# Hybrid layers: twelve column units in the 512-column form, pooling by its band, pool unit in the accumulator banks

**Profiler page.** The page is one execution under the profiler, slowest core; times in us unless marked ns, Lnnn a source line. Parts: engine busy times, 40 slices in busy tenths (PEclk is TensorE's granted clock), DMA queues, the critical chain, the costliest instruction groups (busy, mean ns, idle before and its releaser), DMA issues.

```text
span 2428.2 us, 32677 instructions
## 1 busy us (share of the span) xinstructions
PE 2360.7 (97%) x13244; PEld 2029.9 (84%) x13244; DVE 1568.8 (65%) x1671; ACT 1150.7 (47%) x1232; POOL 148.8 (6%) x193
## 2 busy tenths in 40 slices
PE   7999999989999899999999999999999899999998
PEld 6787888968888688887778888999888798998887
DVE  7666656986567665686575566755655567466555
ACT  5445444344446554454454455533544455334444
POOL 0000190500000000000000000000000000000000
PEclk9999999999999999999999999999999999999999
DMA  6454655224543354534545544435454554444543
GB/s 264 181 185 154 242 204 196 105 80 180 205 182 139 137 190 189 225 139 188 193 163 194 194 173 172 167 153 209 161 193 172 188 192 168 159 179 169 199 170 132
DMA packets 69952, 429.84 MB, mean 177 GB/s; under 512 B 11009, under 2 KB 11297, under 8 KB 24017
## 3 DMA queue, kind: packets, MB, share of 16 engines
q1 hardware_dynamic: 58752, 399.78, 43.0%
q0 software_dynamic: 11088, 28.47, 3.7%
HBM read 427.12 MB, written 5.28 MB: 178 GB/s over the span
## 4 chain that ended last, share of the span: by engine, by line
PE 91%; DVE 6%; ACT 2%; issue 1%; DMA 0%; POOL 0%; DVEq 0%; ACTq 0%
PE pair L749 15%; PE pair L718 11%; PE pair L720 11%; PE pair L719 11%; PE acc L718 10%; PE acc L720 10%; PE acc L719 10%; PE pair L750 7%; DVE work L2183 2%; DVE w_lo L1822 1%; PE pair L776 1%; PE acc L1158 1%; PE acc L1185 1%; PE acc L1174 1%; PE pair L1222 1%
## 5 line engine op out<-in xcount | busy, mean ns | idle before, releaser
L1822 DVE TENSOR_TENSOR w_lo<-raw,w_hi 128x2048 fp32r<-128x2048 f32 (+1 forms) x404 | 862.5, 2162 | 175.0 <-ACT w_hi L1276 169.5
L1276 ACT ACTIVATE w_hi<-raw 128x2048 fp32r<-128x2048 f32 (+1 forms) x404 | 718.2, 1806 | 85.5 <-PE acc L720 54.2
L749 PE MATMUL pair<-act,w_hi 128*128 128x512 f32 x1536 | 543.9, 398 | 0.0
L750 PE MATMUL pair<-act,w_lo 128*128 128x256 f32 x1536 | 431.1, 281 | 0.0
L749 PEld LDWEIGHTS pair<-act,w_hi 128*128 128x128 f32 x1536 | 288.5, 188 | 70.3
L718 PE MATMUL acc<-w_hi,hid_hi 128*128 128x512 f32 x848 | 336.6, 397 | 8.3 <-DVE hid_lo L1875 6.2
L720 PE MATMUL acc<-w_hi,hid_lo 128*128 128x512 f32 x848 | 331.7, 391 | 0.0
L719 PE MATMUL acc<-w_lo,hid_hi 128*128 128x512 f32 x848 | 331.4, 391 | 0.0
L750 PEld LDWEIGHTS pair<-act,w_lo 128*128 128x128 f32 x1536 | 290.1, 189 | 1.9
L718 PE MATMUL pair<-act,w_hi 128*128 128x256 f32 x960 | 275.0, 286 | 2.5 <-DVE w_lo L1822 2.5
L719 PE MATMUL pair<-act,w_hi 128*128 128x256 f32 x960 | 271.6, 283 | 0.0
(11 more groups left out here) (254 smaller groups left out, 3060.8 us busy)
## 6 DMA issues: line engine op xcount, KB each, us to landing
raw<-weights SPq DMA_DIRECT2D x356, 1024.0 KB, 6.7
raw<-weights SPq DMA_DIRECT2D x48, 512.0 KB, 3.9
work<-bias_scratch POOLq DMA_DIRECT2D x32, 192.0 KB, 2.9
val<-gains POOLq DMA_DIRECT2D x11, 512.0 KB, 4.0
bias_scratch<-bias_rows POOLq DMA_DIRECT2D x4, 1024.0 KB, 20.1
work<-ret_gn_w POOLq DMA_DIRECT2D x8, 256.0 KB, 5.3
work<-ret_gn_b POOLq DMA_DIRECT2D x8, 256.0 KB, 5.9
work<-table_pool POOLq DMA_DIRECT2D x2, 1024.0 KB, 6.9
```

Of the source, the lines that this page charges most:

```text
L749: mm(tiles(o[:, b:b + 512]), h[:, k, cs], act[:, :, k, :], start=k == 0, stop=False)
L750: last = mm(o[:, b:b + SEQ], l[:, k, cs], act_hi[:, k, :], start=False, stop=k == KT - 1)
L1276: run(w_hi[slot][:, part], raw[slot][:, part], ACT.Copy).then_inc(hi_done, 1)
L1822: tt(w_lo[slot][:, part], raw[slot][:, part], w_hi[slot][:, part].bitcast(F32), ALU.subtract).then_inc(lo_done, 1)
```

**Starting point.**

- time, median of 3: 2430.28 us (2428.66 to 2430.33)
- the profiled execution: 2429.94 us, span 2428.2 us
- TensorE matmul busy: 2360.7 us (97%), 13244 instructions
- TensorE weight load busy: 2029.9 us (84%)
- VectorE busy: 1568.8 us (65%)
- ScalarE busy: 1150.7 us (47%)
- mean granted TensorE clock: 0.993 of full
- DMA: 429.84 MB, mean 177 GB/s
- the chain that ended last: PE 91%, DVE 6%, ACT 2%, issue 1%

**Task.**

```python
POOL_WINDOWS = (2, 4, 8, 16)

def short_conv_mixer(b_gate, c_gate, xin, conv_w, w_out):
    u = c_gate * xin
    y = lax.conv_general_dilated(u, conv_w, ...)      # 3 taps, depthwise
    return (b_gate * y) @ w_out

def multiscale_pool_mixer(u, w_pool, pool_scale):
    ...                                   # p: windowed mean minus u, one window for each of 4 groups
    y = jnp.einsum("bsgc,gcd->bsgd", p, w_pool).reshape(B, S, W)
    return y * pool_scale

def hybrid_layer(x, ...):
    h = rms_norm_2(x, g_mix)
    proj = h @ w_in
    b_a, c_a, x_a, u_p, q, k, v, ga, gp, gt = jnp.split(proj, split_points(), axis=-1)
    y_a = short_conv_mixer(b_a, c_a, x_a, conv_w, w_a_out)
    y_p = multiscale_pool_mixer(u_p, w_pool, pool_scale)
    y_t = windowed_gqa(q, k, v, rel_bias, sink) @ w_attn_out
    merged = jax.nn.sigmoid(ga) * y_a + jax.nn.sigmoid(gp) * y_p + jax.nn.sigmoid(gt) * y_t
    x = x + merged @ w_o
    h2 = rms_norm_2(x, g_ffn)
    gate, up = jnp.split(h2 @ w_gu, [D_FF_2], axis=-1)
    return x + (jax.nn.silu(gate) * up) @ w_down
```

**Modification.** Per layer, the second Q unit and the units of attention output, pool gate, last conv inputs, b, conv gate and conv output go from `unit_f` to `unit_both`. The low half of each piece is copied by ScalarE into the unit's destination, VectorE joins onto it in place, and gates and sigmoids follow the joins. The first of two chunks that the next stage needs is rounded inside the next unit. The pooling's matmuls leave out the tokens where the pooling matrix is zero. The pool unit writes the accumulator banks (`acc`) instead of pairs. The diff, cut to its core:

```diff
@@ -332,8 +332,8 @@
         x = sb("x", [P, 2, D])
         act = sb("act", [P, 2, KT, SEQ], F32R)
         act_hi, act_lo = act[:, 0, :, :], act[:, 1, :, :]
-        hid_hi = sb("hid_hi", [P, KT, SEQ], F32R)
-        hid_lo = sb("hid_lo", [P, KT, SEQ], F32R)
+        hid_both = sb("hid", [P, 2, KT, SEQ], F32R)
+        hid_hi, hid_lo = hid_both[:, 0, :, :], hid_both[:, 1, :, :]
         val = sb("val", [P, 2, 1024])
         gate = sb("gate", [P, 2, 1024])
         cols = sb("cols", [P, n_cols])
@@ -736,7 +736,7 @@
                         middle()
                 S.u += 1
 
-            def unit_both(quarter=None):
+            def unit_both(both=act, quarter=None):
 
                 for piece in range(2):
                     o = open_pair()
@@ -746,8 +746,8 @@
                             quarter()
                         b, cs = 512 * n, slice(n * P, (n + 1) * P)
                         for k in range(KT):
-                            mm(tiles(o[:, b:b + 512]), h[:, k, cs], act[:, :, k, :], start=k == 0, stop=False)
-                            last = mm(o[:, b:b + SEQ], l[:, k, cs], act_hi[:, k, :], start=False, stop=k == KT - 1)
+                            mm(tiles(o[:, b:b + 512]), h[:, k, cs], both[:, :, k, :], start=k == 0, stop=False)
+                            last = mm(o[:, b:b + SEQ], l[:, k, cs], both[:, 0, k, :], start=False, stop=k == KT - 1)
                     close(last)
                 S.u += 1
 
@@ -1200,9 +1200,9 @@
                         turn(j, sum(1 for s in HEADS_AT if s + 3 <= slot))
 
                 first_unit("F")
-                unit_f(middle=turn_first)
+                unit_both(quarter=turn_first)
                 unit_kv()
-                qkv = [S.p - 3, S.p - 2, S.p - 1]
+                qkv = [S.p - 4, S.p - 3, S.p - 2, S.p - 1]
                 for f in range(7):
                     unit = unit_t if f in (2, 3) else unit_f
                     unit(middle=lambda: at_half(2 * f + 1), quarters=lambda piece: at_quarter(2 * f + piece))
@@ -1211,22 +1211,25 @@
                     at_half(2 * f + 2)
                 await_chunks(2)
                 for i in range(2):
-                    unit_f(hid_hi, hid_lo)
+                    unit_both(hid_both)
                 pe.wait_ge(table, 16 * TABLES_POOL[layer])
                 for use in up:
                     await_drained(use)
+                reach = max(POOL_WINDOWS) // 2
                 for i in range(2):
                     o = open_pair()
                     for k in range(4 * i, 4 * i + 4):
-                        for s in range(2):
-                            last = mm(o[:, (k % 4) * SEQ:(k % 4 + 1) * SEQ], H_UP[:, s, k * P:(k + 1) * P],
-                                      H_POOL[:, k // 2, s, :], start=s == 0, stop=s == 1)
+                        b = (k % 4) * SEQ
+                        for s, t0, t1, start, stop in ((0, 0, P - reach, True, True), (1, P - reach, SEQ, True, False),
+                                                       (0, P - reach, P + reach, False, True)):
+                            last = mm(o[:, b + t0:b + t1], H_UP[:, s, k * P:(k + 1) * P],
+                                      H_POOL[:, k // 2, s, t0:t1], start=start, stop=stop)
                     last.then_inc(pair_full, 1)
-                unit_f()
-                unit_f()
+                unit_both()
+                unit_both()
                 await_chunks(2)
                 for i in range(2):
-                    o = open_pair()
+                    o = acc[:, i, :]
                     h, l = open_piece(i, 2 * P)
                     for n in range(4):
                         cs = slice((n % 2) * P, (n % 2 + 1) * P)
@@ -1706,9 +1709,27 @@
                     act.wait_ge(out_drained, base + 4 * i + 4)
                     round_chunk(hid_hi[:, four(i), :])
 
-                for i in range(2):
-                    o, done, slot = result(i == 0)
-                    run(H_Q[:, four(i), :], tiles(o[:]), ACT.Copy).then_inc(done, 1)
+                def low_unit(dst, between=None):
+
+                    due = S.split == S.u + 1
+                    for piece in range(2):
+                        if due:
+                            split_piece(S.u + 1, piece)
+                        piece_done(piece)
+                        low_half(dst[:, 512 * piece:512 * (piece + 1)])
+                        if piece == 0 and between is not None:
+                            between()
+                    S.split += 1 if due else 0
+                    S.u += 1
+
+                def sigmoid(dst):
+                    for piece in range(2):
+                        await_value()
+                    run(dst, dst, ACT.Sigmoid).then_inc(opened, 1)
+
+                o, done, slot = result(True)
+                run(H_Q[:, four(0), :], tiles(o[:]), ACT.Copy).then_inc(done, 1)
+                low_unit(H_Q[:, four(1), :].rearrange("p k t -> p (k t)"))
                 next_unit()
                 o, done, slot = use()
                 run(H_K, tiles(o[:, 0:512]), ACT.Copy)
@@ -1747,41 +1768,42 @@
                 next_unit()
                 c_part()
                 for i in range(2):
-                    next_unit()
-                    use()
+                    low_unit(val[:, i, :])
                 ahead(S.u + 1)
                 for i in range(2):
                     use(False)
                     await_drained(S.p - 1)
                     round_chunk(hid_hi[:, four(i), :])
-
-                def sigmoid(dst):
-                    next_unit()
-                    o, done, slot = use()
-                    run(dst, o[:], ACT.Sigmoid).then_inc(done, 1)
-
+                low_unit(H_SIGP[:, 0, :])
+                sigmoid(H_SIGP[:, 0, :])
+                low_unit(H_SIGP[:, 1, :])
+                split_piece(S.u + 1, 0)
+                sigmoid(H_SIGP[:, 1, :])
+                split_piece(S.u + 1, 1)
+                S.split += 1
+                S.u += 1
+                low_unit(val[:, 1, :])
+
+                def product_chunk(i):
+                    await_value()
+                    round_chunk(hid_hi[:, four(i), :])
+
+                low_unit(gate[:, 0, :])
+                low_unit(gate[:, 1, :], between=lambda: product_chunk(0))
+                ahead(S.u + 1)
+                product_chunk(1)
                 for i in range(2):
-                    sigmoid(H_SIGP[:, i, :])
+                    low_unit(H_SIGA[:, i, :])
+                    sigmoid(H_SIGA[:, i, :])
+
+                def merged_chunk(i):
+                    await_value()
+                    round_chunk(act_hi[:, four(i), :], tiles(H_MERGED[:, i, :]))
+
+                low_unit(gate[:, 0, :])
+                low_unit(gate[:, 1, :], between=lambda: merged_chunk(0))
                 ahead(S.u + 1)
-                S.u += 1
-                use()
-                use()
-                next_unit()
-                c_part()
-                for i in range(2):
-                    next_unit()
-                    use()
-                    await_drained(S.p - 1)
-                    round_chunk(hid_hi[:, four(i), :])
-                for i in range(2):
-                    sigmoid(H_SIGA[:, i, :])
-                for i in range(2):
-                    ahead(S.u + 1)
-                    S.u += 1
-                    use()
-                    S.v += 1
-                    act.wait_ge(value_ready, S.v)
-                    round_chunk(act_hi[:, four(i), :], tiles(H_MERGED[:, i, :]))
+                merged_chunk(1)
                 S.u += 2
 
             act.wait_ge(root_primed, 1)
...
@@ -2453,28 +2478,42 @@
                     dve.wait_ge(out_full, base + j + 1)
                     copy(val[:, S.c % 2, SEQ * (j % 4):SEQ * (j % 4 + 1)], acc[:, 1, 0:SEQ]).then_inc(out_drained, 1)
 
-                def gated(i, sig, dst, scale=None):
-
-                    o, done, slot = use()
-                    if scale is None:
-                        tt(dst, o[:], sig[:, i, :], ALU.mult).then_inc(done, 1)
-                    else:
-                        for n in range(4):
-                            cs = slice(SEQ * n, SEQ * (n + 1))
-                            last = stt(dst[:, cs], o[:, cs], colv(scale, 4 * i + n), sig[:, i, cs], ALU.mult, ALU.mult)
-                        last.then_inc(done, 1)
-
-                def add(i, term, done=None):
-                    ins = tt(H_MERGED[:, i, :], H_MERGED[:, i, :], term, ALU.add)
-                    if done is not None:
-                        ins.then_inc(done, 1)
-
-                for i in range(2):
-                    ahead(S.u + 1)
+                def join_unit(dst, behind=None, between=None):
+
+                    due = S.split == S.u + 1
+                    for piece in range(2):
+                        if due:
+                            split_piece(S.u + 1, piece)
+                        part = slice(512 * piece, 512 * (piece + 1))
+                        join(dst[:, part], dst[:, part])
```

(137 more changed lines are left out.)

**Predicted.** TensorE was taken to bound the hybrid layers, with room on VectorE and ScalarE. From 2430.3 us, 133 for converted units and 12 for pooling were subtracted and 3 of waits added: 2288 us, range 2277 to 2302.

**Effect.** About level: a run takes 0.43% less time than it did.

The kernel takes 2419.39 us (median of 6 runs, 2417.62 to 2421.1) against 2430.31 us before (6 runs, 2428.66 to 2431.36): ratio 0.9957, interval 0.9947 to 0.9967. That is 10.9 us less, where 142 us less was predicted.

A forecast was written before the change was run, and what follows sets the result against it.

The forecast's parts named there:

- a converted unit would save 5.5 us: Column units of the hybrid layers: 173 ns less for each of 32 weight tiles, 5.5 us a unit, 24 units.
- TensorE bounds these layers: Second hybrid layer's stretch: TensorE sets the time, busy for 158.76 of 160 us at the full clock.
- the other engines have room for the added copies and joins: Second hybrid layer: VectorE busy 94.51 and ScalarE 65.18 of 160 us; per unit they add two joins and two copies.
- The price of a matmul: Column units, per weight tile: 286 + 283 + 283 = 852 ns before, 398 + 281 = 679 ns in the new form.
- 133 was forecast: All 24 converted units, with one 512-column and one 256-column matmul per weight tile: 133 us less.
- The pooling: Pooling, per layer: 32 matmuls at 379 ns, 12.1 us, become 24 costing 5.9 us; two layers save 12.
- 3 us of new waits: Hand-overs at pooling pairs, pool unit and merged chunks, over both hybrid layers: 3 us of waits added.

**Why the prediction was wrong.**

The prediction was that the kernel would fall by 142 us to 2288 us, because a converted unit would save 5.5 us. It fell by 10.9 us to 2419.39 us (ratio 0.9957, interval 0.9947 to 0.9967). The direction held, and so did the reading that TensorE bounds these layers and that the other engines have room for the added copies and joins. The price of a matmul was wrong.

**The main cause.** A converted unit streams as many columns as before, and the columns set its time. The sum priced each weight tile by the recorded durations of its matmuls: 852 ns for three of 256 columns against 679 ns for one of 512 and one of 256. Those records overlap. On the timeline the 256-column matmuls start every 120 ns though each is recorded for 283 ns, and in the new form one of 512 and one of 256 columns take about 236 + 117 ns. So a weight tile went from 360 to about 353 ns (348 in the pool-gate units): both forms stream 768 columns, and joining two matmuls into one removes no column. The weight loads don't set this pace: each matmul has one, yet the next start comes 236 ns behind one matmul and 117 behind the other. With the 512-column matmuls split in two again, and everything else left as changed, the kernel took 2425.12 us: the 512-column form is worth 5.7 us, where 133 was forecast. With 384 of the 256-column matmuls left out of the changed kernel (its result then lacks their terms) it took 2377.44 us, 42.0 us less, or 115 ns for each after adding back 2.0 us of new waits; their recorded duration of 281 ns would have made it 108 us.

The Trainium skill says the same in "TensorE: Matmul & The Clock Gate", Part 2, "Step-by-step: what each phase is for": the drain of one matmul overlaps the fill of the next, so a stream is paced by the columns and not by the latency of one. The trace agrees in kind: 120 ns between starts beside records of 283 ns. The page's formula for the gap of an isolated matmul at the higher clock, columns / 2.4 plus 2.5 ns (Part 2, "Back-to-back issue gap"), would give an estimate of 109 and 216 ns for 256 and 512 columns. The starts in this stream are 120 and 236 ns apart at a granted clock of 1.00, and the measurement decides.

**The check that the rows allowed.** The window read before the prediction held 1187 matmuls in 158.76 us of busy TensorE, 134 ns each, beside durations of 283 ns and more. Count times mean duration would be over 330 us in a window of 160. That ratio alone rules the durations out as prices. Busy share was no warning: it is the union of overlapping records, 99% before and 100% after, whatever each matmul takes. The new form was also already in use in the MLP stages, where its 398 and 281 ns looked cheap for the same reason.

**The pooling.** It was forecast to save 12 us over both layers: 32 matmuls of 379 ns a layer, which become 24 of 190 to 272 ns. The prices were durations again, and the counts didn't match: the 32 were records of the trace. The kernel before issues 16 matmuls a layer here, the changed one 24, and each float32 one leaves two records, so 32 records became 48. By the recorded durations of after (307, 284 and 221 ns, 16 records of each a layer) they would be 13.0 us against 12.1 before, no saving at all. Start to start, a layer's pooling went from 6.72 to 5.34 us. By itself on the kernel before, it brought 2.8 us (ratio 0.9989, 0.998 to 0.9998). The step that failed is the price of this term, 12 us where 2.8 was measured.

**The waits.** 3 us of new waits were forecast. The changed layers have none from the attention output to the conv output, and an old one went: behind the pool unit TensorE used to wait 1.2 us a layer for the low part of the next weights, since VectorE scaled the pool unit's result first. Making that split first on the kernel before removed the wait for the weights but left one of 1.1 us for the pair (2430.68 us, ratio 1.0): the next unit needs both the low weights and the pair that the scaling empties, and VectorE makes them one after the other, so turning their order only changed which came last. The change moves both, the order and the place of the pool unit's result (accumulator banks, so that the scaling holds back no pair), and the 1.4 us on the timeline (7.16 to 5.75 us from the pool unit's start to the next unit's) is its gain in a layer.

**The account.** 5.7 us for the 512-column form, 2.8 us for the pooling, and 2.4 to 2.8 us for the wait behind the pool unit add up to about 11 us; 10.9 was measured. The first two were each measured by a run; the third is read from the traces, and that the new place of the pool unit's result is its needed second half is inferred from the wait that was left, not shown by a run of its own. The profiled traces gain 12.2 us inside the two layers and lose 1.2 between them, where the lower clock level was granted for longer after a 7.0 us wait.

**What to carry to other kernels.**

Price a matmul in a full stream by the distance between starts, or by stage time over count, never by its recorded duration; compare count times mean with the length of the window before using a mean. A change of TensorE's instruction shapes pays by the columns it removes; merging matmuls over the same columns gave 2% of a unit's time. When a wait is named in the profile, look for the other things that the same instruction needs: where one engine makes two of them in turn, changing their order only changes which one the wait names.

**What the runs showed of the hardware.**

All three points are at a granted clock of 1.00.

- In the column units the recorded duration of a matmul is about 163 ns above its start-to-start time in both shapes: 283 against 120 ns for 256 columns, 398 against 236 for 512.
- 512 columns over the two halves of a tile in one matmul take about 236 ns (233 in the pool-gate units), against 240 for two of 256: what the merging of two matmuls, each with its weight load, saves is a few ns.
- The pooling's short float32 matmuls don't scale with their columns. The band leaves 272 of 512 columns of a block (120 + 136 + 16), 53%, but the pooling takes 5.34 of 6.72 us, 79%. By columns the eight blocks would take 3.6 us; the 24 instructions of the layer, each with its own weight loads, take 1.8 us more.
